# Moving the down products of an expert kernel two chunks behind the up products, and across experts

## The chip, the cores and the metric

The kernel runs on one core of a Trainium2 chip. The metric is the device time of one launch in microseconds (us), lower is better. The engines named here are PE (TensorE: matrix products, transposes), DVE (VectorE), ACT (ScalarE) and SP, whose queue issues the weight loads. Every engine works through its own instructions in the order in which they were written and waits, where it must, on counting semaphores that the others raise.

## What is computed

Two layers of a recurrent decoder over 264 tokens (256 of a prompt, 8 decoding). Each layer is a mixer of four branches, a layer norm, a feed-forward part and another layer norm. The feed-forward part of the second layer is a mixture of 8 experts of which each token takes its best two. That part is what the change touches:

```python
def _swiglu(x, wg, wu, wd):
    return (jax.nn.silu(x @ wg) * (x @ wu)) @ wd

def _moe(x, router, router_b, wg, wu, wd):
    xt = x.reshape(B * L, D)
    logits = (xt @ router).astype(F32) + router_b
    top_v, top_i = lax.top_k(logits, TOP_K)
    top_w = jax.nn.softmax(top_v, axis=-1)
    gate = jnp.sum(jax.nn.one_hot(top_i, N_EXPERTS, dtype=F32) * top_w[..., None], axis=1)
    y = jnp.zeros((B * L, D), F32)
    for e in range(N_EXPERTS):
        y = y + gate[:, e:e + 1] * _swiglu(xt, wg[e], wu[e], wd[e])
```

D is 1024 and the hidden width is 2816. All weights are fp32.

## The kernel before, in words

Everything ahead of the experts (two mixers, a dense feed-forward part, the router) is the same in both kernels and ends near 981 us. From there the experts run one after the other, each on the at most 128 tokens that chose it, until about 1848 us.

**An expert in chunks.** The hidden width is cut into 11 chunks of 256 (`FC` = 11). A chunk needs three weight tiles of 1 MB (128x2048 numbers): two for the up products (`wg` and `wu` beside each other, first and second half of D), and one for the way down. On PE an *up block* (`gate_up`) is 12 products of 512 columns into a bank of the PSUM tensor mA, a *down block* (`down`) is 12 products into the two banks of mW that hold the expert's sum. Between them ACT takes a tanh (L820), DVE multiplies twice (L1282, L1285), PE turns the hidden numbers (`turn_hidden`, two transposes, L2065), ACT copies their rounded part to HEH (L811) and DVE writes what the rounding lost to HEL (L1267). A down block needs both.

**Split weights.** The products run in a rounded fp32 form. So each weight tile is split first: ACT copies the rounded part to a buffer of WH (`round_weights`, L761), DVE writes the rest in place (`split_weights`, L1140). A product uses both, and the tokens come in two parts as well: XEH (ACT, L771) and XEL (DVE, L1216).

**The order of the weights.** `expert_order()` puts the 66 tiles of a pair of experts in a row, and a tile's place in it is its *position* j. Position j lies in slot j mod 11 of a ring of landing buffers (`XSLOTS` = 11), which SP fills again when the tile 11 positions back has been used. Its rounded part lies in buffer `HI_SLOT[j]` of WH, which has four: mostly the one of position j-4, but for positions 31 to 36 the one of position j-3, since 66 isn't a multiple of four. `used(m, j)` is the count that PE raises at the end of a block, and rounding position j waits for the former user of its buffer. ACT and DVE work `AHEAD` = 4 positions ahead of PE.

**Two experts a turn.** A loop over m takes the experts in pairs (u = 0 and 1); its last turn is written out again behind it. So there are boundaries of two kinds: inside a turn, from u = 0 to u = 1 (four of them, here *inner*), and from one turn to the next (three, here *outer*).

**Around a boundary.** The next expert's tokens are gathered by products with a placement matrix (PL), copied by ACT (L766, `keep_rows`), turned by PE (L2036, `turn_rows`), rounded to XEH by ACT in two parts (`round_tokens`) and split to XEL by DVE in two parts (`split_tokens`). The first up block of an expert waits for part 0 of XEL, the second for part 1. The finished sum is copied by ACT to YE (L835) and placed back on the tokens (`scatter`) in four steps during the next expert, with plain fp32 products of weighted placements.

**PE's order before.** In chunk c: first up block, `turn_hidden(c-1)`, second up block, `down(c-1)`. Behind the last chunk of an expert: gather part 1, `turn_hidden(10)`, `turn_rows(0)`, `down(10)`, `turn_rows(1)`; only then come the up blocks of the next expert.

**DVE's and ACT's order before.** In each chunk they split and round three tiles around the work on the hidden numbers. At the end of an expert DVE writes HEL, XEL part 0, splits a tile, XEL part 1, splits a tile.

Of the kernel before, what the change touches and what calls it, by code (L numbers as in the profile page):

```python
# [21 lines left out]
P = 128  # L22
# [6 lines left out]
NE = 8  # L29
# [104 lines left out]
ORDER = expert_order()  # L134
POS = {item: j for j, item in enumerate(ORDER)}
ROW = [3 * (FC * u + c) + part for u, c, part in ORDER]
HI_SLOT = [0, 1, 2, 3] * 7 + [0, 1, 2] * 2 + [0, 1, 2, 3] * 8
assert len(ORDER) == len(HI_SLOT) == PAIR
# [161 lines left out]
def program(nc, A, O):  # L300
    with ExitStack() as ctx:
# [322 lines left out]
        def _(sp):  # L624
# [8 lines left out]
            def load_expert(m, row, j):  # L633

                if m is not None:
                    sp.wait_ge(*used(m, j - XSLOTS))
                if j in (XSLOTS, PAIR):
                    sp.sem_inc(rows_begun, 1)
                sp.dma_start(expert_slot(j), A["moe"][bass.ds(row + ROW[j % PAIR], 1), :, :].rearrange("a p n -> (a p) n"))\
                    .then_inc(slot_in[expert_in[j % XSLOTS]], 16)  # L640
# [6 lines left out]
            for j in (0, 1, 2, 3, 4, 9, 10, 7, 8, 5, 6):  # L647
                if j in in_ring:
                    sp.wait_ge(*in_ring[j])
                load_expert(None, 0, j)  # L650
            tail = last_pair(sp)
            with sp.Fori(0, tail) as m:
                rows = [((m + ahead) & (NE // 2 - 1)) * PAIR for ahead in range(2)]
                for j in range(XSLOTS, PAIR + XSLOTS):
                    load_expert(m, rows[j // PAIR], j)
            with sp.Fori(tail, tail + 1) as m:
                for j in range(XSLOTS, PAIR):
                    load_expert(m, (NE // 2 - 1) * PAIR, j)
# [96 lines left out]
        def moe_scalar(act, nact):  # L755
# [32 lines left out]
            act.sem_inc(down_kept, 1)  # L788
            tail = last_pair(act)

            def experts(m, last):

                for u in range(2):
                    n = 2 * m + u
                    more = not (last and u)
                    nexts = iter(range(POS[u, 0, 0] + AHEAD, POS[u, 0, 0] + AHEAD + PAIR // 2))

                    def round_next():

                        j = next(nexts)  # L800
                        if more or j < PAIR:
                            round_weights(m, j)

                    def keep_turned(c):

                        b = (FC * u + c) % 2
                        act.wait_ge(hidden_turned, n * FC + (c + 3))
                        before = FC * u + c - 2
                        act.wait_ge(*used(m, POS[before // FC, before % FC, 2] if before >= 0 else
                                          POS[1, FC + before, 2] - PAIR))  # L810
                        nact.activation(HEH[:, b, :], mA[:, 2 + b, 0:256], ACT.Copy).then_inc(turned_hi, 1)  # L811

                    for c in range(FC):
                        b = (FC * u + c) % 2
                        if c:
                            keep_turned(c - 1)
                        round_next()
                        act.wait_ge(*used(m, POS[u, c, 1]))
                        act.wait_ge(hidden, n * FC + (c + 1))
                        nact.activation(ETH[:, b, :], mA[:, b, 0:256], ACT.Tanh, scale=0.5).then_inc(tanh_done, 1)  # L820
                        round_next()
                        if c == FC - 3 and more:
                            act.wait_ge(scattered, n * KT + KT)
                            keep_rows(n + 1, 0)
                        if 0 < c < FC - 1:
                            round_next()
                    keep_turned(FC - 1)
                    if more:
                        keep_rows(n + 1, 1)
                        round_tokens(n + 1, 1 - u, 0)  # L830
                    round_next()
                    if more:
                        round_tokens(n + 1, 1 - u, 1)
                    act.wait_ge(*used(m, POS[u, FC - 1, 2]))
                    nact.activation(YE, WF[:, 0:1024], ACT.Copy).then_inc(down_kept, 1)  # L835
                    round_next()
# [306 lines left out]
        def moe_vector(dve, v, link, linked):  # L1143
# [103 lines left out]
            dve.sem_inc(hidden, 2)  # L1247
            tail = last_pair(dve)

            def experts(m, last):  # L1250

                for u in range(2):
                    n = 2 * m + u
                    more = not (last and u)
                    nexts = iter(range(POS[u, 0, 0] + AHEAD, POS[u, 0, 0] + AHEAD + PAIR // 2))

                    def split_next():

                        j = next(nexts)
                        if more or j < PAIR:  # L1260
                            split_weights(dve, v, m, j)

                    def split_turned(c):

                        b = (FC * u + c) % 2
                        dve.wait_ge(turned_hi, n * FC + (c + 1))
                        v.tensor_tensor(HEL[:, b, :], mA[:, 2 + b, 0:256], HEH[:, b, :].bitcast(F32), SUB).then_inc(turned_lo, 1)  # L1267

                    for c in range(FC):
                        b = (FC * u + c) % 2  # L1270
                        if c:
                            split_turned(c - 1)
                        if 2 <= c < 6:
                            add(n, 2 * (c - 2))
                        if c == 6 and more:
                            place_tokens(n + 1)
                            place_gates(n + 1)
                        if c == 8 and more:
                            turned(n + 1, 1 - u)
                        split_next()  # L1280
                        dve.wait_ge(tanh_done, n * FC + (c + 1))
                        v.scalar_tensor_tensor(ETH[:, b, :], ETH[:, b, :], 1.0, mA[:, b, 0:256], ADD, MUL).then_inc(gated, 1)  # L1282
                        dve.wait_ge(gated, n * FC + (c + 1))
                        dve.wait_ge(hidden_turned, n * FC + (c + 1))
                        v.tensor_tensor(HT[:, b, :], ETH[:, b, :], mA[:, b, 256:512], MUL).then_inc(hidden, 1)  # L1285
                        split_next()
                        if 0 < c < FC - 1:
                            split_next()
                    split_turned(FC - 1)
                    if more:  # L1290
                        split_tokens(n + 1, 1 - u, 0)
                    split_next()
                    if more:
                        split_tokens(n + 1, 1 - u, 1)
                    split_next()
# [683 lines left out]
        def moe_tensor(pe, mm):  # L1979
# [71 lines left out]
            pe.sem_inc(hidden_turned, 2)  # L2051
            tail = last_pair(pe)

            def experts(m, last):

                for u in range(2):
                    n = 2 * m + u
                    more = not (last and u)

                    def turn_hidden(c):  # L2060

                        pe.wait_ge(hidden, n * FC + (c + 3))
                        b = (FC * u + c) % 2
                        for q in range(2):
                            ins = nc.tensor.transpose(mA[:, 2 + b, P * q:P * q + P], HT[:, b, P * q:P * q + P], C("ident"))  # L2065
                        ins.then_inc(hidden_turned, 1)

                    def down(c):

                        if c == 0:  # L2070
                            pe.wait_ge(down_kept, n + 1)
                        j, b2 = POS[u, c, 2], (FC * u + c) % 2
                        pe.wait_ge(turned_lo, n * FC + (c + 1))
                        pe.wait_ge(weights_lo, m * PAIR + (j + 1))
                        wh, wl = WH[:, HI_SLOT[j], :], expert_low(j)
                        for q in range(2):
                            for h, w in ((HEH, wh), (HEH, wl), (HEL, wh)):
                                for b in range(2):
                                    ins = mm(mW[:, b, :], h[:, b2, P * q:P * q + P], w[:, D * q + 512 * b:D * q + 512 * b + 512],
                                             c == q == 0 and h is HEH and w is wh, c == FC - 1 and q == 1 and h is HEL)  # L2080
                        ins.then_inc(weights_used, 1)

                    def gate_up(c, part):

                        j, out = POS[u, c, part], mA[:, (FC * u + c) % 2, :]
                        if c == 0:
                            pe.wait_ge(gather_split, 2 * n + (part + 1))
                        pe.wait_ge(weights_lo, m * PAIR + (j + 1))
                        wh, wl = WH[:, HI_SLOT[j], :], expert_low(j)
                        for k in range(4):  # L2090
                            for x, w in ((XEH, wh), (XEH, wl), (XEL, wh)):
                                ins = mm(out, x[:, u, 4 * part + k, :], w[:, 512 * k:512 * k + 512],
# [696 lines left out]
```

## Time and profile before

| what | us |
|---|---|
| median of 3 runs (1871.77 to 1878.16) | 1872.62 |
| the profiled execution's own time | 1871.49 |
| its span, first to last instruction | 1869.7 |
| PE busy in the span | 1770.5 (95%) |
| DVE busy | 1405.5 (75%) |
| ACT busy | 938.0 (50%) |
| moved from and to memory | 402.81 MB, mean 215 GB/s |

The profiled execution took 1871.49 us, 1.8 us more than its span. "Busy" is an average over stages that are bound by different things, so the expert stage is read by its own stretches and by the single instructions at its boundaries.

### The profile page before, as it was taken

The numbers are of one execution on the slowest core, as the hardware profiler recorded it, in microseconds if no ns is written. First come the engines' busy times: TensorE is split into PE (matmuls) and PEld (weight loads), VectorE is DVE, ScalarE is ACT, GpSimd is POOL, SyncE is SP. The second block draws the span as 40 slices with busy tenths as digits, with TensorE's granted clock in tenths as the row PEclk, the third lists the DMA queues.
The fourth block names the chain that finished last, engine by engine and source line by source line (L and its number), as shares of the span: only waits on it lengthen the run. The fifth ranks groups of instructions, "written<-read, shape, count | busy, mean of one in ns | idle before, by whom it ended". The sixth has DMA issues, their size and how long they took to land.

```text
span 1869.7 us, 26377 instructions
## 1 busy us (share of the span) xinstructions
PE 1770.5 (95%) x10104; PEld 1499.3 (80%) x10104; DVE 1405.5 (75%) x1695; ACT 938.0 (50%) x975; POOL 15.2 (1%) x32
## 2 busy tenths in 40 slices
PE   7998999989998999899989989999999989999897
PEld 7967889789997978688868767787777768787685
DVE  4958955566655857976668879797898969888795
ACT  4624323243333632532326666665676666666674
POOL 1000000000001000000000000000000000000000
PEclk9989999989999979999979999999999999999999
DMA  6522312355452522331628978898798979989780
GB/s 261 203 75 107 130 46 104 136 201 182 181 184 79 214 83 100 108 113 60 251 86 297 344 263 347 303 339 311 291 341 313 337 265 341 339 327 344 274 315 23
DMA packets 59595, 402.81 MB, mean 215 GB/s; under 512 B 8704, under 2 KB 9376, under 8 KB 11600
## 3 DMA queue, kind: packets, MB, share of 16 engines
q1 hardware_dynamic: 54432, 393.73, 56.5%
q0 software_dynamic: 1600, 3.97, 0.6%
q10 hardware_dynamic: 3440, 3.41, 0.5%
q8 instruction: 84, 1.38, 0.3%
q14 instruction: 39, 0.32, 0.1%
HBM read 396.60 MB, written 4.49 MB: 215 GB/s over the span
## 4 chain that ended last, share of the span: by engine, by line
PE 80%; DVE 10%; ACT 4%; issue 3%; DMA 1%; SPq 0%; DVEq 0%; ACTq 0%
PE mA L2141 49%; PE mW L2141 29%; ACT WH L761 2%; DMA slots<-in_w_in_dram 1%; DVE slots_rounded L1492 1%; PE mA L2065 1%; DVE SQ L1422 1%; DVE SCR L1337 1%; PE mW L2144 0%; DVE V L1923 0%; DVE SCR L1651 0%; DVE BIG L1720 0%; DVE HEL L1267 0%; DVE SQ L1899 0%; ACT L884 0%
## 5 line engine op out<-in xcount | busy, mean ns | idle before, releaser
L1140 DVE TENSOR_TENSOR ring_low<-ring,WH 128x2048 fp32r<-128x2048 f32 x216 | 493.0, 2289 | 91.6 <-ACT WH L761 90.9
L761 ACT ACTIVATE WH<-ring 128x2048 fp32r<-128x2048 f32 x212 | 405.1, 1913 | 74.6 <-PE mW L2141 61.3
L2141 PE MATMUL mA<-XH,slots_rounded 128*128 128x264 f32 x1696 | 363.2, 290 | 2.6 <-DVE SCR L1404 2.6
L2141 PE MATMUL mA<-WH,XEH 128*128 128x512 f32 x704 | 296.2, 421 | 8.8 <-DVE XEL L1216 7.3
L2141 PEld LDWEIGHTS mA<-XH,slots_rounded 128*128 128x128 f32 x1696 | 279.1, 190 | 8.6 <-issue 4.7
L2141 PE MATMUL mA<-WH,XEL 128*128 128x512 f32 x704 | 279.2, 397 | 0.0
L2141 PE MATMUL mA<-ring_low,XEH 128*128 128x512 f32 x608 | 242.0, 398 | 0.0
L2141 PE MATMUL mA<-XL,slots_rounded 128*128 128x264 f32 x672 | 192.9, 287 | 0.0
L2141 PEld LDWEIGHTS mA<-WH,XEH 128*128 128x128 f32 x704 | 134.4, 191 | 40.3 <-DVE ring_low L1140 11.4
L2141 PEld LDWEIGHTS mA<-WH,XEL 128*128 128x128 f32 x704 | 134.0, 190 | 32.3
L932 ACT ACTIVATE BIG<-mA,half 128x264 f32<-128x264 f32 x64 | 30.8, 481 | 208.2 <-PE mA L2141 208.2
L2141 PEld LDWEIGHTS mA<-ring_low,XEH 128*128 128x128 f32 x608 | 116.3, 191 | 22.7
L2141 PE MATMUL mW<-WH,HEH 128*128 128x512 f32 x352 | 114.3, 406 | 19.1 <-DVE HEL L1267 19.1
L2141 PEld LDWEIGHTS mA<-XL,slots_rounded 128*128 128x128 f32 x672 | 127.4, 190 | 2.1 <-issue 1.2
L2141 PE MATMUL mA<-BIG,slots 128*128 128x264 f32 x512 | 121.1, 386 | 2.5 <-DVE BIG L1511 2.5
L1140 DVE TENSOR_TENSOR more_low<-more_ring,WH 128x2048 fp32r<-128x2048 f32 x48 | 109.9, 2289 | 17.8 <-ACT WH L761 17.6
L2141 PE MATMUL mW<-WH,HEL 128*128 128x512 f32 x352 | 111.1, 397 | 0.0
L2141 PEld LDWEIGHTS mA<-BIG,slots 128*128 128x128 f32 x512 | 94.3, 190 | 17.4 <-DVE BIG L1511 3.4
L1492 DVE TENSOR_TENSOR slots_rounded<-slots,slots_rounded 128x1024 fp32r<-128x1024 f32 x84 | 100.3, 1219 | 6.3 <-ACT slots_rounded L919 5.1
L811 ACT ACTIVATE HEH<-mA 128x256 fp32r<-128x256 f32 x88 | 33.8, 384 | 136.9 <-PE mA L2065 136.8
L761 ACT ACTIVATE WH<-more_ring 128x2048 fp32r<-128x2048 f32 x48 | 91.9, 1914 | 20.1 <-PE mW L2141 16.7
L1106 ACT ACTIVATE FWH<-slots 128x2048 fp32r<-128x2048 f32 x34 | 65.2, 1921 | 71.8 <-PE mA L2141 46.3
(442 smaller groups left out, 3124.5 us busy)
## 6 DMA issues: line engine op xcount, KB each, us to landing
ring<-in_moe_dram SPq DMA_DIRECT2D x216, 1024.0 KB, 4.8
slots<-in_w_in_dram SPq DMA_DIRECT2D x58, 1024.0 KB, 4.8
more_ring<-in_moe_dram SPq DMA_DIRECT2D x48, 1024.0 KB, 4.8
slots<-in_ffn_up_dram SPq DMA_DIRECT2D x22, 1024.0 KB, 4.9
slots<-in_ffn_down_dram SPq DMA_DIRECT2D x12, 1024.0 KB, 4.8
slots<-in_w_branch_dram SPq DMA_DIRECT2D x8, 1024.0 KB, 5.2
slots<-in_w_out_dram SPq DMA_DIRECT2D x8, 1024.0 KB, 4.8
con<-in_const_dram SPq DMA_DIRECT2D x1, 1441.5 KB, 14.3
```

The costliest lines, as they stand in the source:

```text
L761: nact.activation(WH[:, HI_SLOT[j % PAIR], :], expert_slot(j), ACT.Copy).then_inc(weights_hi, 1)
L811: nact.activation(HEH[:, b, :], mA[:, 2 + b, 0:256], ACT.Copy).then_inc(turned_hi, 1)
L932: nact.activation(GT[:, gate % GR, :], acc("gate", l, gate), ACT.Tanh, scale=0.5, bias=hc("bgate", KT * item[1] + 2 * item[2] + q))\
L1106: nact.activation(w.rounded, w.raw, ACT.Copy).then_inc(hi_done, 2)
L1140: v.tensor_tensor(expert_low(j), expert_slot(j), WH[:, HI_SLOT[j % PAIR], :].bitcast(F32), ALU.subtract)\
L1337: v.scalar_tensor_tensor(dst[:, i, back:TP], src[:, i, 0:TP - back], pc(w, 4 * i + 3 - back), dst[:, i, back:TP], MUL, ADD)
L1422: yield from linked_up(v.reciprocal(OT[:, tiles, :], OT[:, tiles, :]))
L1492: v.tensor_tensor(halves_of(w.low, half), halves_of(w.raw, half), halves_of(w.rounded, half).bitcast(F32), SUB).then_inc(lo_done, 1)
L2065: ins = nc.tensor.transpose(mA[:, 2 + b, P * q:P * q + P], HT[:, b, P * q:P * q + P], C("ident"))
L2141: return nc.tensor.matmul(out, w, x, start=start, stop=stop, skip_group_check=True)
```

## The change

The order of the work in the expert stage is written anew. The products, the transposes and the weight tiles stay the same in kind and number.

- **Down two chunks behind.** `chunk_steps` gives the steps c = 2 to 12 of an expert. Step c has the two up blocks of chunk c, then `turn_hidden(c-1)`, then `down(c-2)`. Step 2 has no down block, step 3 has two (down 0 between its up blocks, down 1 behind them).
- **Across experts.** Steps 11 and 12 take the up blocks of chunks 0 and 1 of the *next* expert; beside them run `down(9)` and `down(10)` of the old one. The four up blocks of the very first expert stand ahead of the loop. Each engine's entry into the loop (`last_pair`, a register load) so comes after them. The last expert has no next one (`LAST_ORDER`).
- **Tokens of the next expert.** Gathering moves one step up: part 0 behind step 8, part 1 and `turn_rows(0)` behind step 9, `turn_rows(1)` in step 10. On DVE, XEL part 0 stands behind the hidden products of step 10, and part 1 at the end of step 10.
- **Scatter.** Its four parts move from chunks 2 to 5 to steps 3 to 6. They stay plain fp32 products with weighted placements.
- **Loads.** SP loads the tiles in the new order of positions. `HI_SLOT`, `AHEAD` and `XSLOTS` stay as they are, so positions 31 to 36 still take over their WH buffer from three positions back. Those are now the up blocks of the next expert's chunks 0 and 1 and the last two down blocks.

```diff
-def expert_order():
-
-    seq = []
+def next_chunk(u, c):
+
+    return (0, u, c) if c < FC else (u, 1 - u, c - FC)
+
+
+def chunk_steps(u, last):
+
+    for c in range(2, FC + 2):
+        x = next_chunk(u, c)
+        x = None if last and x[0] else x
+        ups = [x + (part,) for part in range(2)] if x else []
+        yield c, ups[0:1] + [(0, u, 0, 2)] * (c == 3) + ups[1:2] + [(0, u, c - 2, 2)] * (c >= 3)
+
+
+def expert_order(last):
+
+    seq = [(0, 0, c, part) for c in range(2) for part in range(2)]
     for u in range(2):
-        for c in range(FC):
-            seq += [(u, c, 0), (u, c, 1)]
-            if c:
-                seq.append((u, c - 1, 2))
-        seq.append((u, FC - 1, 2))
+        for c, items in chunk_steps(u, last):
+            seq += items
     return seq
...
@@ ACT, experts(m, last)
+                    for c, items in chunk_steps(u, last):
...
+                        ahead = [j + AHEAD for j in at if more or j + AHEAD < PAIR]
+                        if c == 10 and more:
+                            keep_rows(n + 1, 1)
+                            round_tokens(n + 1, 1 - u, 0)
+                        for j in ahead:
+                            if j - AHEAD < up:
+                                round_weights(m, j)
...
+                        if up >= 0:
+                            bend(m, u, c, up)
+                        if up >= 0 or c == FC:
+                            keep_turned(m, u, c - 1, last and u)
+                        if c == 10 and more:
+                            round_tokens(n + 1, 1 - u, 1)
+                        for j in ahead:
+                            if up <= j - AHEAD < at[-1] or j - AHEAD == at[-1] and c < FC + 1:
+                                round_weights(m, j)
@@ DVE, experts(m, last)
+                        for j in ahead:
+                            if j - AHEAD < up:
+                                split_weights(dve, v, m, j)
+                        if up >= 0:
+                            gate(m, u, c)
+                        if c == 10 and more:
+                            split_tokens(n + 1, 1 - u, 0)
+                        if up >= 0 or c == FC:
+                            split_turned(m, u, c - 1)
+                        for j in ahead:
+                            if j - AHEAD >= up:
+                                split_weights(dve, v, m, j)
+                        if c == 10 and more:
+                            split_tokens(n + 1, 1 - u, 1)
@@ PE, experts(m, last)
+                        if 3 <= c < 7:
                             pe.wait_ge(down_kept, n + 1)
-                            scatter(n, 2 * (c - 2), PGT[:, 1 - u, :])
...
+                            scatter(n, 2 * (c - 3), PGT[:, 1 - u, :])
+                        for item in items:
+                            part = item[3]
+                            if part == 2:
+                                if item[2] == c - 2:
+                                    turn_hidden(m, u, c - 1) if c < FC + 1 or more else None
+                                    if c == 10 and more:
+                                        turn_rows(n + 1, 1)
+                                down(m, u, item[2], last)
+                            else:
+                                gate_up(m, u, c, part, pos(item, last))
...
+                        if c == 9 and more:
+                            gather_rows(n + 1, 1)
+                            turn_rows(n + 1, 0)
```

DVE at the end of an expert with u = 0, before: HEL is the rest of the turned hidden numbers, XEL that of the next tokens, ring_low a split weight tile, V_59 the hidden numbers.

```order
L1282 SCALAR_TENSOR_TENSOR V_59<-V_59,mA 128x256 [waits tanh_done]
L1285 TENSOR_TENSOR V_59<-V_59,mA 128x256 [waits hidden_turned,gated]
L1139 REGISTER_ALU
L1140 TENSOR_TENSOR ring_low<-ring,WH 128x2048 [waits weights_hi]
L1267 TENSOR_TENSOR HEL<-mA,HEH 128x256 [waits turned_hi]
L1215 REGISTER_ALU
L1216 TENSOR_TENSOR XEL<-mW,XEH 128x512 [waits gather_kept]
L1139 REGISTER_ALU
L1140 TENSOR_TENSOR ring_low<-ring,WH 128x2048 [waits weights_hi]
L1215 REGISTER_ALU
L1216 TENSOR_TENSOR XEL<-mW,XEH 128x512 [waits gather_kept]
```

The same place now, step 10 of u = 0, directly behind the split of position 32; the two of ring_low are those of positions 33 and 34:

```order
L1291 REGISTER_ALU
L1292 SCALAR_TENSOR_TENSOR V_59<-V_59,mA 128x256 [waits tanh_done]
L1295 TENSOR_TENSOR V_59<-V_59,mA 128x256 [waits hidden_turned,gated]
L1248 REGISTER_ALU
L1249 TENSOR_TENSOR XEL<-mW,XEH 128x512 [waits gather_kept]
L1286 TENSOR_TENSOR HEL<-mA,HEH 128x256 [waits turned_hi]
L1172 REGISTER_ALU
L1173 TENSOR_TENSOR ring_low<-ring,WH 128x2048 [waits weights_hi]
L1172 REGISTER_ALU
L1173 TENSOR_TENSOR ring_low<-ring,WH 128x2048 [waits weights_hi]
L1248 REGISTER_ALU
L1249 TENSOR_TENSOR XEL<-mW,XEH 128x512 [waits gather_kept]
```

Before, one split tile stood between the two parts of XEL; now two do, and HEL.

PE between the last up block of an expert with u = 0 and the next expert, before (the 12 products of the down block in 7 rows; V_59 rows are `turn_hidden`, con rows `turn_rows`):

```order
L2065 MATMUL mA<-con,V_59 128x128 [waits hidden]
L2065 MATMUL mA<-con,V_59 128x128
L2033 ISA
L2036 MATMUL mW<-con 128x128 [waits rows_kept]
L2036 MATMUL mW<-con 128x128 x3
L2074 REGISTER_ALU [waits turned_lo]
L2141 MATMUL mW<-WH,HEH 128x512 [waits weights_lo]
```

And now, behind the up blocks of step 10, with the start of the down block of chunk 8:

```order
L2094 REGISTER_ALU
L2097 MATMUL mA<-con,V_59 128x128 [waits hidden]
L2097 MATMUL mA<-con,V_59 128x128
L2072 REGISTER_ALU
L2075 MATMUL mW<-con 128x128 [waits rows_kept]
L2075 MATMUL mW<-con 128x128 x3
L2106 REGISTER_ALU [waits turned_lo]
L2185 MATMUL mW<-WH,HEH 128x512 [waits weights_lo]
```

The down block behind these transposes was that of the chunk just turned (10); it is now the one of two chunks back, and what follows it is the first up block of the next expert.

## Rows read from the trace of the kernel before

**Rows 1.** The page: busy time of the engines, and the chain's shares.

```profile
PE 1770.5 (95%) x10104; PEld 1499.3 (80%) x10104; DVE 1405.5 (75%) x1695; ACT 938.0 (50%) x975; POOL 15.2 (1%) x32
...
PE 80%; DVE 10%; ACT 4%; issue 3%; DMA 1%; SPq 0%; DVEq 0%; ACTq 0%
```

**Rows 2.** Stretches: length, busy us (instructions) by engine, clock, DMA; their sum.

```profile
1092.00:1200.00 108.00, 105.10 (x460) 83.47 (x458) 94.13 (x80) 74.29 (x63) 0.00 (x0) 0.98 0.85 321
...
sum 869.00, PE 836.28 PEld 665.94 DVE 727.89 ACT 569.94 POOL 0.00; mean PE 104.54 PEld 83.24 DVE 90.99 ACT 71.24 POOL 0.00
```

**Rows 3.** Stretches: two at half clock, one between boundaries.

```profile
1087.60:1091.00 3.40, 3.40 (x9) 2.65 (x8) 0.13 (x1) 0.00 (x0) 0.00 (x0) 0.51 0.00 0
1097.80:1101.20 3.40, 3.40 (x10) 2.63 (x9) 3.40 (x2) 1.04 (x1) 0.00 (x0) 0.50 0.48 200
...
1104.00:1157.00 53.00, 53.00 (x238) 43.07 (x237) 48.84 (x46) 36.46 (x30) 0.00 (x0) 1.00 0.89 344
```

**Rows 4.** Waits in 980 to 1860: us in total, times, longest.

```profile
PE mW L2141 <- DVE HEL L1267: 19.1, 12, 2.4
...
PE mA L2141 <- DVE XEL L1216: 7.3, 5, 1.8
```

**Rows 5.** Timeline of PE, inner boundary: start, length, what, idle before.

```profile
1071.78 0.39 PE L2141 MATMUL mA<-WH,XEH 128*128 128x512 f32 x1
...
1074.56 0.38 PE L2065 MATMUL mA<-con,V 128*128 128x128 f32 x2
1074.69 0.48 PE L2141 MATMUL mA<-WH,XEH 128*128 128x512 f32 x1
...
1079.46 0.73 PE L2141 MATMUL mW<-WH,HEH 128*128 128x512 f32 x2 [1.74 <-DVE HEL L1267]
...
1087.27 1.01 PE L2141 MATMUL mW<-WH,HEH 128*128 128x512 f32 x2 [2.36 <-DVE HEL L1267]
...
1091.71 0.60 PE L2036 MATMUL mW<-con 128*128 128x128 f32 x4
1092.06 0.48 PE L2141 MATMUL mA<-WH,XEH 128*128 128x512 f32 x1
...
1096.88 0.49 PE L2141 MATMUL mA<-WH,XEH 128*128 128x512 f32 x1 [1.79 <-DVE XEL L1216]
```

**Rows 6.** Timeline of ACT, same boundary: two roundings of weights.

```profile
1071.98 1.92 ACT L761 ACTIVATE WH<-more_ring 128x2048 fp32r<-128x2048 f32 x1 [2.40 <-PE mW L2141]
...
1091.91 1.91 ACT L761 ACTIVATE WH<-ring 128x2048 fp32r<-128x2048 f32 x1 [6.04 <-PE mW L2141]
```

**Rows 7.** Timeline of DVE, same boundary.

```profile
1081.91 0.41 DVE L1282 SCALAR_TENSOR_TENSOR V<-V,mA 128x256 f32<-128x256 f32 x1
1082.36 0.42 DVE L1285 TENSOR_TENSOR V<-V,mA 128x256 f32<-128x256 f32 x1
1084.51 2.29 DVE L1140 TENSOR_TENSOR ring_low<-ring,WH 128x2048 fp32r<-128x2048 f32 x1 [1.73 <-ACT WH L761]
1086.72 0.42 DVE L1267 TENSOR_TENSOR HEL<-mA,HEH 128x256 fp32r<-128x256 f32 x1
...
1096.06 0.68 DVE L1216 TENSOR_TENSOR XEL<-mW,XEH 128x512 fp32r<-128x512 f32 x1
```

**Rows 8.** Timelines of PE and ACT at the first outer boundary.

```profile
1200.18 0.49 PE L2141 MATMUL mA<-WH,XEH 128*128 128x512 f32 x1 [0.72 <-issue]
...
1210.49 0.44 PE L2065 MATMUL mA<-con,V 128*128 128x128 f32 x2 [1.73 <-DVE V L1285]
...
1205.41 1.92 ACT L761 ACTIVATE WH<-ring 128x2048 fp32r<-128x2048 f32 x1 [2.61 <-issue]
```

**Rows 9.** Timeline of PE at the end of the last expert.

```profile
1844.04 0.73 PE L2141 MATMUL mW<-WH,HEH 128*128 128x512 f32 x2 [1.01 <-DVE HEL L1267]
...
1848.29 1.15 PE L2141 MATMUL mW<-con 128*128 128x264 f32 x4 [1.19 <-ACT con L835]
```

More of the change, by code:

```diff
@@ L795, in experts @@
                     more = not (last and u)
[L796 to L822, printed above, removed]
+                    for c, items in chunk_steps(u, last):
+                        x = next_chunk(u, c) + (1,)
+                        at = [pos(item, last) for item in items]
+                        up = pos(x, last) if x in items else -1
+                        ahead = [j + AHEAD for j in at if more or j + AHEAD < PAIR]
[6 more added lines that the diff above has]
+                        if c == 9 and more:
@@ L1269, in experts @@
[L1269 to L1275, printed above, removed]
+                    for c, items in chunk_steps(u, last):
+                        x = next_chunk(u, c) + (1,)
+                        up = pos(x, last) if x in items else -1
+                        ahead = [j for j in (pos(item, last) + AHEAD for item in items) if more or j < PAIR]
+                        if 3 <= c < 7:
+                            add(n, 2 * (c - 3))
+                        if c == 7 and more:
@@ L1284, in experts @@
[L1284 to L1294, printed above, removed]
@@ L2058, in experts @@
                     more = not (last and u)
[L2060 to L2070, printed above, removed]
-                            pe.wait_ge(down_kept, n + 1)
[L2072 to L2092, printed above, removed]
-                                         part == k == 0 and x is XEH and w is wh, part == 1 and k == 3 and x is XEL)
-                        ins.then_inc(weights_used, 1)
@@ L2096, in experts @@
[L2096 to L2106 removed]
+                    for c, items in chunk_steps(u, last):
+                        if 3 <= c < 7:
+                            pe.wait_ge(down_kept, n + 1)
+                            scatter(n, 2 * (c - 3), PGT[:, 1 - u, :])
[9 more added lines that the diff above has]
+                                gate_up(m, u, c, part, pos(item, last))
+                        if c == 2:
+                            turn_hidden(m, u, 1)
+                        if c == 8 and more:
@@ L2109, in experts @@
                             gather_rows(n + 1, 0)
-                    if more:
-                        gather_rows(n + 1, 1)
-                    turn_hidden(FC - 1)
-                    if more:
-                        turn_rows(n + 1, 0)
-                    down(FC - 1)
-                    if more:
-                        turn_rows(n + 1, 1)
+                        if c == 9 and more:
+                            gather_rows(n + 1, 1)
+                            turn_rows(n + 1, 0)
             with pe.Fori(0, tail) as m:
```

136 lines of the change are left out of this document (90 added, 46 removed).

## The prediction, as it was put on record before the changed kernel had run

> **What bounds the kernel now.** I read the page first. PE is busy for 95% of the span and makes up 80% of the chain of waits [rows 1]. The change touches the expert stage alone, so the next view is a table of stretches, one for each expert: in the 869 us from 981 to 1850, PE is busy for 836.28 [rows 2]. That leaves 32.7 us of idle time in the whole stage. Then the clock: at the inner boundaries there are stretches of 3.4 us with a granted clock of 0.5, which is the lower of PE's two levels, 1.2 GHz [rows 3]. I counted seven between 1000 and 1850 us, two at each inner boundary and one at the last; each costs half of its length, 1.7 us, together 11.9 us. Between boundaries PE has no idle time at all, with DVE at 48.84 of 53 us beside it (92%) and the loads at 344 GB/s [rows 3]. So PE's own work bounds the stage, and 32.7 + 11.9 = 44.6 us is all that any new order could give.
>
> The waits name the boundaries: the down blocks wait for HEL (19.1 us), the first up blocks for XEL (7.3 us) [rows 4]. The timeline of PE shows how one inner boundary loses 1.74 + 2.36 + 1.79 = 5.89 us idle [rows 5]. A wait costs a little more than its idle time. The up block that began at 1074.69 had to end 2.86 us later at the latest (an undisturbed one takes 2.78, from 1071.78 to 1074.56), the next began at 1079.46, so 1.91 us were lost for 1.74 idle: 0.17 more [rows 5]. An inner boundary so costs 5.89 + 3 x 0.17 = 6.4 us, four of them 25.6. The end of the stage has 1.01 and 1.19 us idle [rows 9]. The outer boundaries have the rest: 32.7 - 4 x 5.89 - 2.2 = 6.9 us idle, with some eight waits 8.3 us.
>
> **What goes.** A down block now comes a whole step after its hidden numbers were turned (two up blocks of 2.78 us and more), so no down block waits for HEL. `turn_hidden` comes behind both up blocks instead of between them, which gives tanh and the two DVE products 2.78 us more. At the very end the wait of 1.01 goes, with its 0.17: -1.2 us. The copy to YE, the placing back and the 1.19 stay.
>
> **What comes.** The new order puts DVE's two parts of XEL into step 10, and the first up blocks of the next expert, which wait for them, only one down block later. Take an inner boundary and count from T, the end of the second up block of step 10 (position 29). Rounding position 32 takes over the buffer of 29, so ACT starts at T + 0.2 (a rounding follows the end of its predecessor's block by 0.20, 1071.98 after 1071.78 [rows 5, 6]) and ends at T + 2.1. DVE's rows then have, in this order, the split of 32 (2.21 from start to start, 1084.51 to 1086.72), the two hidden products (0.45 + 0.34) and XEL part 0 (0.68) [rows 7], and PE starts 0.14 after XEL ends (1096.74 to 1096.88 [rows 5, 7]). Sum: 2.15 + 2.21 + 0.79 + 0.68 + 0.14 = T + 5.97. PE has, from T, the turned hidden numbers (0.14), `turn_rows` (0.35) and a down block (2.78) [rows 5], and is ready at T + 3.27. Wait: 2.7 us, where there was none.
>
> The second is longer. Position 34 takes over the buffer of position 31, which is that very first up block of the next expert. It ends at T + 8.75. Rounding of 34: + 0.2 + 1.91; its split: + 0.03 + 2.21; and only behind it stands XEL part 1, for which the second up block waits: + 0.68 + 0.14. That makes T + 13.93 against T + 8.75. Wait: 5.2 us. So an inner boundary costs 7.9 us instead of 6.4. Four times: +6.0 us.
>
> At an outer boundary the buffers come from four positions back, so the split ahead of XEL part 0 ends by T + 1.6 and part 0 is in time (T + 3.2 against 3.27). The last tile split ahead of part 1, position 67, takes over the buffer of 63, chunk 8's down block, which ends at T + 3.27: its rounding ends at T + 5.4, its split at T + 7.8, XEL part 1 at T + 8.5, and PE starts its second up block at T + 8.63 instead of T + 6.05. Wait: 2.6 us. The loop's own turn stays: PE lost 0.72 to it without waiting for an engine, ACT 2.61, which at the first outer boundary passed on to PE as 1.73 [rows 8]. With the longer distances ACT's 2.61 is covered (by my count 3.1 us are left), PE's 0.7 isn't. Three outer boundaries: 3 x 2.6 + 1.5 = 9.3 against 8.3: +1.0 us.
>
> **Edits put at nothing or little.** Scatter, placements and gathering shift by a step with as many instructions as before. In a step, the second tile is split 4.2 us before PE wants it, which covers the placements' 1.4 us on DVE. SP's loads are as many, each behind the same use 11 positions back, and the stage moves no faster than the 344 GB/s that it reached [rows 3]. If that cover went, each late tile would cost what it is late. The entry into the loop now stands behind four up blocks instead of ahead of all: the only row near is the 0.72 of a loop's turn [rows 8]. It can cost nothing, if the register load runs ahead of the products, or that and ACT's 2.6; I take 0.5.
>
> **The clock.** Before, both longer waits of an inner boundary were followed by 3.4 us at half clock, the wait of 1.73 at the outer one wasn't [rows 3, 5, 8]. New are waits of 2.7 and 5.2 at the inner boundaries and of 2.6 at the outer ones. All of them followed by such a stretch would be 11 (+4 x 1.7 = +6.8), none -11.9; I take 8, nearest to what rows show of waits of 2 us and more: +1.7. The Trainium skill ("TensorE: Matmul & The Clock Gate", section "Why this matters for your kernels") says that long idle gaps between bursts of matmuls send the clock back to half. Its gap is longer than any wait here before, yet the rows have seven falls; by the page alone only the four waits of 5.2 us would fall, three fewer than before, and the sum would be 6.8 us lower. The rows decide.
>
> **Sum.** 6.0 + 1.0 - 1.2 + 0.5 + 1.7 = +8.0 us on the profiled execution's 1871.5: 1879.5. The median of the runs is 1.1 above that execution, so I say 1880.5, 0.4% above 1872.6. The forecast is no change that can be measured, to the slow side; 0.5% (9.4 us) is about what a measurement of this kernel can tell.
>
> **Rivals.**
>
> - *All boundary waits go* (0.10). The down blocks beside the next expert's up blocks fill everything: 44.6 - 1.2 us go, 1829. For it: 26.4 of the 32.7 us idle are named as waits for HEL and XEL. Against it: XEL part 1 stands behind a tile whose buffer comes free only when the first of the waiting blocks has ended. The trace's order of 1091.91, 1096.06 and 1096.88 shows that very chain at one tile's length before [rows 5 to 7].
> - *The bubble stays as it is* (0.20). The four buffers of WH set the pace through the positions with three, whoever stands there: what is lost at a boundary is the round trip of a buffer, 0.2 + 1.9 + 2.2 + 0.1 = 4.4 us with what stands between, and moving down blocks changes neither. Then 1872.6, at most 2 us less for the end. For it: ACT waits 6.04 us for a buffer at the boundary [rows 6]. Against it: the waits before were for HEL, not for tiles. The Trainium skill ("Perfetto Trace Analysis", section "Optimization Strategy") has this as a rule: bubbles that repeat can mean too few buffers for the next tile. It speaks against any gain here, and by that rule, too, the time stays.
> - *DVE falls behind: slower* (0.15). DVE is at 92% between boundaries [rows 3], and it now stands idle through the 5.2 us wait with its work still to do. The place is the step after the boundary; it decides when a split is over 4.2 us late. Then each of 8 experts waits one split more, 2.2 + 0.17: 8 x 2.4 = 19 us on top of +8: 1900. Against it: PE stands still for as long as DVE does, so the lead isn't lost; that keeps it low.
>
> **How the numbers follow.** My own case has 0.55 and its range is 1872 to 1889 (clock -6 to +5, loop entry to +2, each walk good to 0.5 us at seven places). 0.22 of it lies above 1882, 0.32 within 0.5%, 0.01 below. The bubble's 0.20 is 0.18 same and 0.02 faster, DVE's 0.15 slower, the full gain's 0.10 faster. Faster 0.13, same 0.50, slower 0.37. For 8 in 10 the range leaves out the full gain and the far half of DVE's case: 1866 to 1893.
>
> **What would show it.** In the profile after: no PE wait for HEL before the end (19.1 us to under 1); PE's waits for XEL up from 7.3 us to 4 x (2.5 + 5.0) + 3 x 2.4 = 37 us, in 11 waits, the longest 5.0; each inner boundary with two idle times, 2.5 and 5.0, with the first up block of the next expert between them; DVE idle for some 5 us ahead of the split before XEL part 1, released by ACT's rounding; 6 to 11 stretches at half clock. I am wrong if the wait for XEL is below 20 us in total, if PE waits for split tiles (ring_low, more_low) in the steps between, or if idle time appears away from step 11.

## The result, and the profile after

The changed kernel takes 1883.29 us (median of 9 runs, 1879.88 to 1884.96) against 1873.77 us of the kernel before (9 runs beside them): a ratio of 1.0048, 95% interval 1.0039 to 1.0058. The forecast was 1880.5, range 1866 to 1893, "no change that can be measured, to the slow side". It is half a per cent slower, at the very edge of what was called no change; the interval lies wholly above 1, so the loss is real, if small. The profiled execution has a span of 1881.5 us against 1869.7.

The same parts of the page and of the waits as [rows 1, 4], now of the changed kernel (waits in 970 to 1870 us: total, times, longest):

```profile
PE 1777.5 (94%) x10104; PEld 1506.2 (80%) x10104; DVE 1399.4 (74%) x1695; ACT 937.6 (50%) x975; POOL 15.2 (1%) x32
```

```profile
PE mA L2185 <- DVE XEL L1249: 36.2, 11, 5.0
```

There is no row of PE waiting for HEL any more (19.1 us before, [rows 4]). The waits for XEL went from 7.3 us to 36.2, in 11 waits, the longest 5.0. The line was forecast as 37 us in 11 waits, the longest 5.0.

The first inner boundary on PE (start, length, what, idle time before and who ended it), against [rows 5]:

```profile
1077.39 0.38 PE L2097 MATMUL mA<-con,V 128*128 128x128 f32 x2
...
1077.96 0.71 PE L2185 MATMUL mW<-WH,HEH 128*128 128x512 f32 x2
...
1083.34 0.49 PE L2185 MATMUL mA<-WH,XEH 128*128 128x512 f32 x1 [2.35 <-DVE XEL L1249]
...
1092.56 0.79 PE L2185 MATMUL mA<-WH,XEH 128*128 128x512 f32 x1 [5.00 <-DVE XEL L1249]
...
1098.12 0.89 PE L2185 MATMUL mW<-WH,HEH 128*128 128x512 f32 x2
```

And on DVE, from the split of position 32 to XEL part 1, against [rows 7]:

```profile
1079.54 2.29 DVE L1173 TENSOR_TENSOR more_low<-more_ring,WH 128x2048 fp32r<-128x2048 f32 x1 [0.49 <-ACT WH L784]
1081.74 0.41 DVE L1292 SCALAR_TENSOR_TENSOR V<-V,mA 128x256 f32<-128x256 f32 x1
1082.19 0.42 DVE L1295 TENSOR_TENSOR V<-V,mA 128x256 f32<-128x256 f32 x1
1082.53 0.68 DVE L1249 TENSOR_TENSOR XEL<-mW,XEH 128x512 fp32r<-128x512 f32 x1
1083.13 0.41 DVE L1286 TENSOR_TENSOR HEL<-mA,HEH 128x256 fp32r<-128x256 f32 x1
1083.46 2.28 DVE L1173 TENSOR_TENSOR ring_low<-ring,WH 128x2048 fp32r<-128x2048 f32 x1
1089.54 2.29 DVE L1173 TENSOR_TENSOR ring_low<-ring,WH 128x2048 fp32r<-128x2048 f32 x1 [3.79 <-ACT WH L784]
1091.75 0.68 DVE L1249 TENSOR_TENSOR XEL<-mW,XEH 128x512 fp32r<-128x512 f32 x1
```

T is 1077.39 here, where the transposes begin. The walk put the first up block at T + 5.97; it began at T + 5.95. The second was put at T + 13.93 and began at T + 15.17, because the block before it ran partly at half clock. In the row at 1089.54, DVE idles 3.79 us (some 5 were forecast) for ACT's rounding, and ACT for its part waits for that block:

```profile
1087.60 1.91 ACT L784 ACTIVATE WH<-ring 128x2048 fp32r<-128x2048 f32 x1 [4.66 <-PE mA L2185]
```

So PE waits for XEL, XEL stands behind a tile, and the tile's buffer is held by PE's own block just ended. That is the ring of waits that the prediction describes.

The clock, in stretches (length, busy us and instructions of PE, PEld, DVE, ACT, POOL; clock; DMA), as [rows 3]:

```profile
1084.90:1088.30 3.40, 2.66 (x7) 1.55 (x5) 0.84 (x1) 0.70 (x1) 0.00 (x0) 0.50 0.07 29
1091.70:1098.50 6.80, 5.94 (x15) 4.69 (x16) 0.73 (x2) 0.42 (x1) 0.00 (x0) 0.50 0.03 12
1200.90:1204.30 3.40, 3.40 (x9) 2.67 (x8) 1.54 (x1) 0.00 (x0) 0.00 (x0) 0.50 0.43 183
1104.00:1157.00 53.00, 53.00 (x238) 43.09 (x237) 49.88 (x41) 38.49 (x32) 0.00 (x0) 1.00 0.91 343
```

From 1000 us to the end of the expert stage the clock is at half for 44.4 us, against 23.9 before. Between boundaries nothing changed (last row): PE has no idle time.

### The profile page after: what moved, and what is told of

Same layout as the page of the kernel before. It is cut to its first block, busy times and chain, and to the rows that moved or that the text cites. A ratio compares the mean times of both kernels' runs of the same rounds, so it can differ in the third digit from the quotient of the medians.

```text
span 1881.5 us, 26388 instructions
## 1 busy us (share of the span) xinstructions
PE 1777.5 (94%) x10104; PEld 1506.2 (80%) x10104; DVE 1399.4 (74%) x1695; ACT 937.6 (50%) x975; POOL 15.2 (1%) x32
## 4 chain that ended last, share of the span: by engine, by line
PE 81%; DVE 11%; ACT 3%; issue 3%; DMA 1%; DVEq 0%; ACTq 0%; SPq 0%
PE mA L2185 51%; PE mW L2185 28%; DVE slots_rounded L1531 1%; ACT WH L784 1%; PE mA L2097 1%; DVE SCR L1376 1%; DMA slots<-in_w_in_dram 1%; DVE SQ L1461 1%; DVE XEL L1249 0%; PE mW L2188 0%; DVE V L1962 0%; DVE SCR L1690 0%; PE mW L2075 0%; DVE BIG L1759 0%; DVE SQ L1938 0%
## 5 line engine op out<-in xcount | busy, mean ns | idle before, releaser
L2185 PE MATMUL mA<-WH,XEH 128*128 128x512 f32 x704 | 295.3, 419 | 38.9 <-DVE XEL L1249 36.2
L2185 PE MATMUL mA<-ring_low,XEH 128*128 128x512 f32 x584 | 230.3, 394 | 0.0
L2185 PEld LDWEIGHTS mA<-ring_low,XEH 128*128 128x128 f32 x584 | 109.8, 188 | 23.4
L952 ACT ACTIVATE slots_rounded<-slots 128x1024 fp32r<-128x1024 f32 x84 | 84.4, 1051 | 14.5 <-DMA slots<-in_w_in_dram 11.3
```

The lines of the kernel that those rows point to most:

```text
L952: nact.activation(halves_of(w.rounded, half), halves_of(w.raw, half), ACT.Copy).then_inc(hi_done, 1)
L2185: return nc.tensor.matmul(out, w, x, start=start, stop=stop, skip_group_check=True)
```

## The experiments

Seven kernels were run, each beside the kernel before on the same chip. Experiments 1, 2, 3 and 6 are compared with 1872.41 us of the kernel before, 4, 5 and 7 with 1871.60. The span before the expert stage varies by a few us between executions (the first up block of an expert began between 978 and 985 us), so the lengths of the stage are given too.

| kernel | median us | ratio to before, 95% | stage, us | XEL waits, us | half clock after 1000 us |
|---|---|---|---|---|---|
| before | 1872.4 | | 866.6 | 7.3 | 23.9 |
| changed | 1883.3 | 1.0048 (1.0039 to 1.0058) | 877.8 | 36.2 | 44.4 |
| XEL part 1 early | 1839.5 | 0.983 (0.9813 to 0.9846) | 836.1 | 9.4 | 6.8 |
| XEL both parts early | 1827.6 | 0.977 (0.975 to 0.979) | 822.0 | none | 0 |
| three buffers elsewhere | 1847.5 | 0.9875 (0.9852 to 0.9899) | 841.4 | 15.9 | 3.4 |
| XEL part 0 early only | 1866.3 | 0.9976 (0.9965 to 0.9987) | 861.6 | 26.8 | 27.3 |
| waits filled with products | 1866.0 | 0.9976 (0.9956 to 0.9996) | 860.9 | 2.0 | 0 |
| before, tokens first | 1874.1 | 0.9997 (0.9982 to 1.0013) | 870.9 | 0.2 | 27.3 |
| before, three buffers elsewhere | 1860.4 | 0.9941 (0.9924 to 0.9958) | 855.0 | 0.2 | 3.4 |

The stage is from the first up block to the placing back behind the last expert, and the half clock is counted to its end; the 3 to 4 us at half clock with which the stage begins in every one of these kernels are left out. Stage, waits and half clock are of each kernel's one profiled execution, which isn't always near the median: for the three buffers elsewhere it is the fastest of four (1842.8 us, the others up to 1852.0). The changed kernel's ratio is to the 1873.77 us of its own comparison.

**1. XEL part 1 early.** Theory A: the waits come from DVE's order. Theory B: the buffers of WH set the pace, whatever stands in the queue.

```diff
+                        if c == 10 and more:
+                            split_tokens(n + 1, 1 - u, 1)
                         for j in ahead:
                             if j - AHEAD >= up:
                                 split_weights(dve, v, m, j)
-                        if c == 10 and more:
-                            split_tokens(n + 1, 1 - u, 1)
```

> The changed kernel with one edit on DVE: in step 10 XEL part 1 stands ahead of the two split tiles (positions 33 and 34) instead of behind them. Theory A (the waits come from DVE's order: XEL stands behind a tile whose buffer comes free late): the wait of 5.0 us at each of the four inner boundaries and that of 2.4 us at the three outer ones go, only the first wait of an inner boundary (2.5 us) stays, PE's waits for XEL fall from 36.2 to some 10 us in 4, and with fewer stretches at half clock the time falls by 28 to 38 us, to 1845 to 1855. Theory B (the buffers of WH set the pace, whatever stands in DVE's queue): PE waits for a split tile (ring_low, more_low) of about the same length instead, and the time stays within 5 us of 1883.

It took 1839.5 us, 44 less than the changed kernel. Waits for XEL and for split tiles in this run:

```profile
PE mA L2185 <- DVE XEL L1249: 9.4, 4, 2.4
...
PEld mA L2185 <- DVE ring_low L1173: 2.2, 6, 0.4
```

Of the waits for XEL only the four first ones of the inner boundaries are left, and no wait for a tile took the place of the others (2.2 us in pieces of at most 0.4, which are weight loads that wait while products still run). Theory B falls. The time is 5.5 us below the range expected. The waits that are gone account for 28 us (26.8 idle and 0.17 for each of seven), the low end of the 28 to 38 us expected in all; PE works 30 us less at half clock, and half of that is 15 us more.

**2. Both parts early.** Part 0 stands first in step 10, part 1 behind the split of position 32.

```diff
+                        if c == 10 and more:
+                            split_tokens(n + 1, 1 - u, 0)
                         for j in ahead:
                             if j - AHEAD < up:
                                 split_weights(dve, v, m, j)
+                        if c == 10 and more:
+                            split_tokens(n + 1, 1 - u, 1)
                         if up >= 0:
                             gate(m, u, c)
-                        if c == 10 and more:
-                            split_tokens(n + 1, 1 - u, 0)
...
-                        if c == 10 and more:
-                            split_tokens(n + 1, 1 - u, 1)
```

> The changed kernel with XEL part 0 as the first thing of step 10 on DVE and part 1 directly behind the split of position 32, both ahead of the hidden products. Theory A: no PE wait for XEL is left at all, the boundaries run without idle time except for the loop's own turn (about 1.5 us twice), half clock all but disappears, and the time is 1828 to 1838: the whole 44.6 us of idle time and half clock of the kernel before, less the loop's turns and the 1.2 us at the end. By my count the tightest place is then the down block at position 33, whose tile is split 0.3 us before PE wants it; if a split takes longer there, 4 x 1 us more. Theory B: waits for split tiles take the place of the waits for XEL, 1875 to 1885. Theory C (DVE is short of time as a whole, 92% busy between boundaries): waits appear in the steps behind the boundary, 1850 to 1870.

1827.6 us: 2.3% below the kernel before, and the fastest here. The whole stage, and 10 us behind an inner boundary:

```profile
980.00:1802.00 822.00, 818.11 (x3634) 656.83 (x3634) 719.61 (x620) 568.02 (x474) 0.00 (x0) 1.00 0.86 324
1090.00:1100.00 10.00, 10.00 (x46) 8.12 (x45) 9.97 (x8) 9.44 (x8) 0.00 (x0) 1.00 0.97 383
```

PE is idle for 3.9 of 822 us, and behind the first 3.6 us of the stage the clock is full. The same inner boundary, PE and DVE:

```profile
1075.18 0.38 PE L2097 MATMUL mA<-con,V 128*128 128x128 f32 x2
...
1078.62 0.40 PE L2185 MATMUL mA<-WH,XEH 128*128 128x512 f32 x1
...
1084.10 0.38 PE L2097 MATMUL mA<-con,V 128*128 128x128 f32 x2
1084.23 0.72 PE L2185 MATMUL mW<-WH,HEH 128*128 128x512 f32 x2
```

```profile
1076.76 0.68 DVE L1249 TENSOR_TENSOR XEL<-mW,XEH 128x512 fp32r<-128x512 f32 x1
1077.36 2.28 DVE L1173 TENSOR_TENSOR more_low<-more_ring,WH 128x2048 fp32r<-128x2048 f32 x1
1079.56 0.69 DVE L1249 TENSOR_TENSOR XEL<-mW,XEH 128x512 fp32r<-128x512 f32 x1
...
1081.28 4.54 DVE L1173 TENSOR_TENSOR ring_low<-ring,WH 128x2048 fp32r<-128x2048 f32 x2
```

XEL part 1 ends at 1080.25, 1.1 us ahead of the block that needs it. The next down block began at 1084.23 without a wait; the split of its tile (the first of the two at 1081.28) ended near 1083.5, 0.7 us ahead. DVE is busy for 9.97 of 10 us right behind the boundary and yet PE doesn't wait: theory C falls too, though in this stretch DVE has no room left. The rival "all boundary waits go", given 0.10 for the changed kernel, is what this order of DVE gives: it was priced at 1829.

**3. Three buffers elsewhere.** The table alone is changed: `[0, 1, 2, 3] * 7 + [0, 1, 2] * 2 + [0, 1, 2, 3] * 8` becomes `[0, 1, 2, 3] * 3 + [0, 1, 2] * 2 + [0, 1, 2, 3] * 12`.

> The changed kernel with one edit in the table HI_SLOT: the six positions that take over their buffer from three positions back are 15 to 20 (the middle of the first expert) instead of 31 to 36. DVE's order stays. Theory A with position 34 taking over the buffer of 31 as the reason for the long wait: an inner boundary becomes like an outer one, its two waits (2.5 and 5.0 us) turn into one of 2.4 us, the waits for XEL fall from 36.2 to 7 x 2.4 = 17 us, the time by 20 to 30 us (half clock included), to 1853 to 1863. Rival (the long wait comes from DVE having two tiles and HEL ahead of XEL part 1, wherever their buffers come from): the wait stays at 4 to 5 us and the time within 6 us of 1883. If three buffers are too few in the middle of an expert as well, waits for split tiles appear at positions 18 to 20 and take some of it back.

1847.5 us. The waits for XEL:

```profile
PE mA L2185 <- DVE XEL L1249: 15.9, 7, 2.3
```

Seven of at most 2.3 us instead of eleven: the inner boundaries have become like the outer ones. No wait of PE over 0.5 us appeared in the middle of an expert. So the long wait needs both, XEL behind the tile *and* that tile's buffer being that of the first of the waiting blocks. The time is 5.5 us below the range expected; the profiled execution has only 3.4 us at half clock after 1000 us.

**4. XEL part 0 early only.** As in experiment 2 for part 0; part 1 stays at the end of step 10.

> The changed kernel with XEL part 0 alone moved, to the head of step 10 on DVE; part 1 stays behind the two split tiles. By my walk the two waits are independent: the first wait of an inner boundary (2.5 us, four times) goes, the second (5.0) and the outer one (2.4) stay, XEL waits 36.2 to 26 us in 7. Time 1868 to 1875 (10.5 us of waits, the rest half clock). If instead the second wait only absorbs what the first loses (the buffer of position 34 would then come free by something else than the first up block's end), the time stays near 1883.

```profile
PE mA L2185 <- DVE XEL L1249: 26.8, 7, 5.0
```

The first waits go, the 5.0 and 2.3 stay, as by the walk. 1866.3 us is 2 us below the range.

**5. Waits filled.** It measures the half clock apart from the waits. PE runs useless products while it would wait.

```diff
+                                if c == FC:
+                                    b = (FC * u + 10) % 2
+                                    for _ in range(((10, 21), (0, 9))[u][part]):
+                                        mm(mA[:, 2 + b, 0:P], C("ident"), C("ident"))
                                 gate_up(m, u, c, part, pos(item, last))
```

> The changed kernel with useless products added on PE (128 columns of the identity into a bank that is about to be overwritten) ahead of the first two up blocks of the next expert: 10 and 21 at an inner boundary, 9 at an outer one. They stand where PE waits for XEL, so as long as they are shorter than the waits they cost nothing, and XEL comes no earlier. It measures the half clock by itself: the changed kernel has 44 us at half clock after 1000 us. If that stretch costs what I think (the part of it in which PE works, halved, 17 to 20 us), the time falls to 1863 to 1870 although PE does more, with the waits for XEL shorter and their ends where they were. Rival: the half clock costs nothing, since DVE and ACT set the pace at the boundaries and PE catches up; then the time stays within 4 us of 1883. If a filling product takes over 0.25 us, the fillings are longer than the waits and take some of it back.

1866.0 us, 17 less than the changed kernel, with 35 us more of work on PE (by the rows of the eleven fillings). The fillings at the first inner boundary and the wait left behind them:

```profile
1080.89 2.39 PE L2189 MATMUL mA<-con 128*128 128x128 f32 x20
...
1086.25 4.85 PE L2189 MATMUL mA<-con 128*128 128x128 f32 x42
1091.41 0.49 PE L2189 MATMUL mA<-WH,XEH 128*128 128x512 f32 x1 [0.32 <-DVE XEL L1249]
```

They last 2.39 and 4.85 us, just under the waits of 2.35 and 5.00 with their 0.17 each. The clock is full in the stage, behind its first 3 us:

```profile
983.00:1843.00 860.00, 854.23 (x3935) 690.80 (x3934) 720.05 (x620) 566.77 (x473) 0.00 (x0) 1.00 0.83 309
```

The stage is 16.9 us shorter. So the half clock costs the changed kernel 17 us, and the waits by themselves cost the other 39 (experiment 2 against this one: 860.9 to 822.0). The rival that half clock costs nothing is refuted.

**6. The kernel before, tokens first.** The same cure on the old order, by moving `round_tokens(n + 1, 1 - u, 1)` and `split_tokens(n + 1, 1 - u, 1)` ahead of the next tile's rounding and split.

> The kernel BEFORE (down blocks one chunk behind, none across experts) with the same cure: at the end of an expert both parts of the next tokens are rounded and split ahead of the next two tiles. It asks how much of a gain needs the down blocks moved. The third wait of an inner boundary (1.79 us for XEL) goes, with the half clock behind it (1.7 us); the two waits for HEL (1.74 and 2.36 us) stay: 4 x 3.6 = 14 us less, 1857 to 1865. If moving the down blocks adds nothing of its own, this run must come out at the time of the one with both parts of XEL early; I expect it 25 to 35 us slower than that.

This one went against me: 1874.1 us, no change, where 1857 to 1865 was expected. The waits show why:

```profile
PE mW L2139 <- DVE HEL L1266: 19.1, 12, 2.4
...
PE mA L2063 <- DVE V L1284: 14.6, 7, 2.2
...
PE mA L2139 <- DVE XEL L1215: 0.2, 1, 0.2
```

The wait for XEL is gone and a new one of up to 2.2 us has come two up blocks later, at the transposes of the new expert's first hidden numbers. DVE at that place:

```profile
1094.66 2.29 DVE L1139 TENSOR_TENSOR ring_low<-ring,WH 128x2048 fp32r<-128x2048 f32 x1 [1.11 <-ACT WH L761]
1097.37 4.49 DVE L1139 TENSOR_TENSOR ring_low<-ring,WH 128x2048 fp32r<-128x2048 f32 x2 [0.42 <-ACT WH L761]
1101.79 0.41 DVE L1281 SCALAR_TENSOR_TENSOR V<-V,mA 128x256 f32<-128x256 f32 x1
1102.23 0.42 DVE L1284 TENSOR_TENSOR V<-V,mA 128x256 f32<-128x256 f32 x1
```

And in the kernel before, at the same place:

```profile
1102.02 0.42 DVE L1282 SCALAR_TENSOR_TENSOR V<-V,mA 128x256 f32<-128x256 f32 x1 [0.46 <-ACT V L820]
```

In the old order the boundary leaves four tiles to be split in a row, and the hidden products stand behind three of them. DVE comes to them no earlier than before (at 1101.79; in the kernel before it stood ready at 1101.56), so PE, held up no longer by XEL, now waits for them. I had read the third wait as the last of a boundary; it was only the first of two with the same cause. Nor does XEL part 1 come early here: DVE idles 5.24 us for its rounded part, since `turn_rows(1)` stands behind `down(10)` in the old order:

```profile
1092.85 0.69 DVE L1215 TENSOR_TENSOR XEL<-mW,XEH 128x512 fp32r<-128x512 f32 x1 [5.24 <-ACT XEH L771]
```

So the old order isn't cured by that edit, and the new one is: with its tokens early the new order is 46.5 us faster than the old one with its tokens early. That is the worth of the new order as a whole, with its moved gathering and `turn_rows`; the down blocks alone were not moved in any run, nor was `turn_rows(1)` moved ahead of `down(10)` in the old order.

**7. The kernel before, three buffers elsewhere.** The table of experiment 3 in the old kernel.

> The kernel BEFORE with the same edit in HI_SLOT as in the run of the changed one: the positions with three buffers are 15 to 20 instead of 31 to 36. If the long waits for HEL at the inner boundaries (1.74 and 2.36 us; 0.57 at the outer ones) come from ACT and DVE being held by a tile whose buffer comes free late, inner boundaries become like outer ones: 4 x 3 us of waits and most of seven stretches at half clock go, 1850 to 1860. That is the rival that WH's buffers made the bubbles. If the waits for HEL come from the down block standing too close behind its transposes alone, they stay at 4.1 us an inner boundary and the time within 4 us of 1873.

```profile
PE mW L2141 <- DVE HEL L1267: 20.5, 20, 1.7
...
PE mA L2065 <- DVE V L1285: 5.2, 7, 1.9
```

1860.4 us, 0.4 past the slow end of the range. The inner boundaries do lose their long waits (0.7 us before each down block there, as at the outer ones), but two waits of 1.7 us for HEL appear in the middle of each pair's first expert, where the three buffers now are; the total for HEL even rises from 19.1 to 20.5. The time falls mostly since waits that lie apart are hardly followed by half clock: 3.4 us of it against 23.9, worth 10 us, while PE's idle time in the stage falls by 4.5 us (32.6 to 28.1). In the changed kernel three buffers at these places cost nothing (experiment 3). So the bubbles before had two parents, three buffers and a down block too close behind its transposes, and the greater distance cures the second. Against this run, the fastest of the old order, experiment 2 is 33 us faster.

## Why the prediction was right, step by step

- **The bound.** PE's own work, with 44.6 us to be had at most. The bound is the right one, but it was put some 3 us too low: it left out the 0.17 us of each of some twenty waits. Experiment 2 is 44.8 us below the kernel before (1827.6 against 1872.4), and its stage is 44.6 shorter, with PE still idle for 3.9 us of it.
- **What goes.** No down block waits for HEL, and the 1.01 us at the end [rows 9] are gone: PE's only idle times over 0.5 us near the end of the stage are those behind the last down block. Right.
- **What comes at an inner boundary.** 2.7 + 5.2 us forecast, 2.5 + 5.2 measured, four times (idle 2.35 and 5.00, and the 0.17 of each). Experiments 1, 3 and 4 each take away just the part that the walk names. Four boundaries cost 5.2 us more than before, forecast 6.0.
- **At an outer boundary.** 2.6 forecast, 2.4 measured, three times (idle 2.27): XEL part 1 released PE at T + 8.63, as put, though the terms that the forecast names for it add up to 8.44, and PE was ready 0.2 us later than put. The loop's turn was put at 1.5 us for all; two turns cost 1.35 and 1.60 (idle 1.18 and 1.43). Together 2.0 us more than before, forecast 1.0.
- **Entry into the loop.** Put at 0.5, measured at nothing: no idle time of PE stands there.
- **The clock is the term that was mis-sized.** I put 8 stretches of 3.4 us against 7 (+1.7 us). There are nine stretches, four of them twice as long, 13 times 3.4 us in all. Some of it falls into the waits themselves; the part in which PE works is 40.1 us in the stage against 27.0 (both with the half clock at its start), which is +6.5 us. Experiment 5 measures the whole at 17 us. The kernel before already showed that such stretches can't be counted off: at its last inner boundary the waits of 2.35 and 1.79 us were followed by one, at the other three by two.
- **The sum.** In the profiled executions the stage grew by 11.2 us: waits and loop turns +6.0 (5.2 + 2.0 - 1.2 for the end; forecast +6.3 with the loop's entry), clock +6.5 (forecast +1.7), and -1.3 that stays unexplained. Between the medians of nine runs the change is +9.5; forecast was +8.0, on a median for the kernel before that then came out 1.2 us higher. So 1.2 of the 2.8 us by which the time was missed are the starting point, and that the rest is small, with a clock term 4.8 us off, is in part luck.
- **The page on the clock** (the Trainium skill, "TensorE: Matmul & The Clock Gate", section "Why this matters for your kernels") names long idle gaps as what sends the clock down. Here all four waits of 5.0 us were followed by 6.8 us at half clock, but stretches also followed waits of 2.3 us at three inner boundaries and at two outer ones. The direction agrees, the count doesn't.
- **The rival from the buffers** (the Trainium skill, "Perfetto Trace Analysis", section "Optimization Strategy": repeated bubbles can mean too few buffers) was half right. Giving the three-buffer places another home made both kernels faster, the old by 11 us, the changed one by 36. But it is not needed: experiment 2 has them where they were and no wait.

## What to carry to other kernels

When a product is moved away from the result it waits for, look at what now stands nearest to its own input: the wait moves there. Where an engine works through its queue in order, a small urgent operation (0.7 us of token splitting) must not stand behind a large one whose buffer is freed by the very block that waits; count such a ring of waits by hand, since the busy shares hardly tell of it (PE 95% before, 94% after). And run the cure on the old order as well: only that showed that the early tokens alone are worth nothing there.

## What was not expected of the hardware

- Idle time on PE cost 1.4 times its length here, since the clock follows: 39 us of waits took 17 us more at half clock. Filling them with useless products gave 17 us back (experiment 5).
- Whether a wait of 2.3 us is followed by half clock isn't told by its length. In experiment 3 seven such waits were followed by one stretch of 3.4 us, in experiment 1 four waits of 2.4 by two; in the changed kernel, where the 5.0 us wait comes 3.0 to 4.6 us later, three of four. The waits of 5.0 us were followed by it in all eight places (the changed kernel and experiment 4), with 3.4 to 6.8 us.
- A loop's turn costs PE more in the new order: 1.08 to 1.63 us idle in the six kernels that have it, 0.56 to 0.81 in the three of the old one, each at two of the three outer boundaries. Why is not shown. At the first outer boundary it is 1.18 us in the changed kernel against 0.72 [rows 8].

```profile
1217.71 0.49 PE L2185 MATMUL mA<-WH,XEH 128*128 128x512 f32 x1 [1.18 <-issue]
```

- The loads kept up at 383 GB/s over 10 us and 324 GB/s over the whole stage in experiment 2, above the 303 of the changed kernel, without a wait of PE for them.
